# Six of eight branch-gate tiles ahead of the GLU, two of them kept in the states' tile

## What was changed

Gates 4 and 5 of the branch are computed directly behind gates 0 to 3, ahead of the GLU. Their sigmoids are kept in `Xc1`, the second of the states' tiles: in the first three blocks both in its two halves, in the last block one in each `Xc` tile. ScalarE waits for the scan's last states before it writes them, and the copy of the next block's second states into `Xc1` waits for the gates' last product. The branch output then runs over tiles 0 to 5, with the next block's state inputs behind tile 3 as before; gates 6 and 7 keep their place in front of their own `so` tile. The weight loads and the PSUM banks follow the new order.

```diff
+EARLY = 6
@@ mixing_items
-        yield from tiles(b, "gs", range(4))
+        yield from tiles(b, "gs", range(EARLY))
         yield from tiles(b, "glu", range(4))
-        yield from tiles(b, "so", range(4))
-        for i in range(4, 8):
+        yield from tiles(b, "so", range(EARLY))
+        for i in range(EARLY, 8):
             yield from tiles(b, "gs", [i])
             yield from tiles(b, "so", [i])
@@ bank_table
-        for kind, idx in (("gs", range(4)), ("glu", range(4)), ("so", range(4))):
+        for kind, idx in (("gs", range(EARLY)), ("glu", range(4)), ("so", range(EARLY))):
             order += [(b, kind, i, si) for i in idx for si in range(len(subs_of(b)))]
-        order += [(b, kind, i, si) for i in range(4, 8) for kind in ("gs", "so") for si in range(len(subs_of(b)))]
+        order += [(b, kind, i, si) for i in range(EARLY, 8) for kind in ("gs", "so") for si in range(len(subs_of(b)))]
@@ tiles
+        xc_flat = [Xc[i][:, :, :].rearrange("p a b -> p (a b)") for i in range(2)]
+        GS1 = {b: [xc_flat[1][:, 0:512], xc_flat[1][:, 512:1024]] if b < 3 else xc_flat for b in range(4)}
@@ SyncE: copies of the cast weights, in the order of the loads (block 0 of layer 0)
-                        keep(("ga0", "ga1", "ga2", "ga3", "ao0", "ao1", "gs0", "gs1", "glu"))
+                        keep(("ga0", "ga1", "ga2", "ga3", "ao0", "ao1", "gs0", "gs1", "gs2", "glu"))
...
-                        keep(("so0", "gs2", "so1", "gs3"))
+                        keep(("so0", "so1", "gs3"))
@@ TensorE: block
-                for i in range(4):
+                for i in range(EARLY):
                     if i % 2 == 0:
                         Wg = weights(8)
                     gate(i)
...
                 if b < 3:
                     ssm_x(b + 1, 0)
+                Ws = weights(4)
                 for i in range(4, 8):
-                    if i % 2 == 0:
-                        Wg = weights(8)
-                    gate(i)
-                    if i == 4:
-                        Ws = weights(4)
+                    if i >= EARLY:
+                        if i == EARLY:
+                            Wg = weights(8)
+                        gate(i)
                     branch(i)
@@ ScalarE: states
+                if gi == 1 and g > 0:
+                    w.wait_ge(mixs_done, n.at("gs"))
                 copy(Xc[gi % 2][:, :, :], PSUM[:, 6:8, :]).then_inc(xev_done, 1)
@@ ScalarE: block
-                for i in range(4):
+                for i in range(EARLY):
+                    if i == 4:
+                        w.wait_ge(h_done, 4 * (g + 1))
                     for si, (o, wd) in enumerate(subs):
                         n.up("gs")
                         w.wait_ge(mm_done, num("gs", i, si))
-                        act.activation(out=GS0[i][:, o:o + wd], in_=PSUM[:, BANK[b, "gs", i, si], 0:wd], func=AF.Sigmoid,
+                        act.activation(out=(GS0[i] if i < 4 else GS1[b][i - 4])[:, o:o + wd], in_=PSUM[:, BANK[b, "gs", i, si], 0:wd], func=AF.Sigmoid,
                                        bias=p_col(P_BG, l, 16, 8 + i)).then_inc(gs_out, 1)
...
-                for i in range(4, 8):
+                for i in range(EARLY, 8):
@@ VectorE: block
-                        gate = GS0[i][:, o:o + wd] if i < 4 else SG[x % 2][:, 0:wd]
+                        if i < EARLY:
+                            gate = (GS0[i] if i < 4 else GS1[b][i - 4])[:, o:o + wd]
+                        else:
+                            gate = SG[x % 2][:, 0:wd]
```

## The program it belongs to

```python
z = rmsnorm(x) @ w_in            # q | k | v | u (512 channels) | gate logits (2 x 1024)
attn = sliding_window_attention(q, k, v)                  # (.., 512)
y = gelu(Re(C h) + D*u)          # h: diagonal complex SSM scanned over u
ssm = y * sigmoid(y @ w_glu + b_glu)                      # (.., 512), "the branch"
g_attn, g_ssm = split(sigmoid(g + b_gate))                # (.., 1024) each
mixed = g_attn * (attn @ w_attn_o) + g_ssm * (ssm @ w_ssm_o)
x = x + mixed @ w_out
x = x + relu(rmsnorm(x) @ w_up)**2 @ w_down
```

## The kernel as it stood

| | before |
|---|---|
| median time of 3 runs | 2267.91 us (lowest 2266.86) |
| the profiled execution's own time | 2271.48 us |
| span of its slowest core (cores 2257.2 to 2270.2) | 2270.2 us |
| TensorE matmuls busy | 1847.6 us (81%) |
| VectorE busy | 1206.1 us (53%) |
| ScalarE busy | 694.3 us (31%) |
| GpSimd busy | 697.6 us (31%) |
| share of TensorE on the chain that ended last | 64% |

### Profiler output for the unedited kernel

The page is one execution under the profiler, slowest core; times in us unless marked ns, Lnnn a source line. Parts: engine busy times, 40 slices in busy tenths (PEclk is TensorE's granted clock), DMA queues, the critical chain, the costliest instruction groups (busy, mean ns, idle before and its releaser), DMA issues.

```text
span 2270.2 us, 33760 instructions; the slowest of 8 cores (2257.2 to 2270.2 us)
## 1 busy us (share of the span) xinstructions
PE 1847.6 (81%) x10736; PEld 1020.9 (45%) x10878; DVE 1206.1 (53%) x2249; ACT 694.3 (31%) x1185; POOL 697.6 (31%) x959
## 2 busy tenths in 40 slices
PE   0358788887676889999998788888767689999998
PEld 0144343444452445555554334344445245555554
DVE  2948485855533456573444858584553344444444
ACT  1224454443223211111224545443422221111111
POOL 2700414150221236743333040414022123333332
PEclk9758899998888999999999799999888799999999
DMA  8434744333341115544212243433334012222224
GB/s 201 135 73 81 178 123 130 94 105 100 81 96 44 34 18 80 95 79 74 53 38 67 71 116 110 124 109 105 100 81 102 19 27 36 37 37 37 37 38 153
DMA packets 82890, 188.19 MB, mean 83 GB/s; under 512 B 32544, under 2 KB 35360, under 8 KB 82528
## 3 DMA queue, kind: packets, MB, share of 16 engines
q0 software_dynamic: 43568, 143.85, 28.7%
q1 hardware_dynamic: 39152, 42.18, 6.0%
HBM read 214.96 MB, written 36.73 MB: 111 GB/s over the span
## 4 chain that ended last, share of the span: by engine, by line
PE 64%; DVE 15%; issue 6%; ACT 6%; DMA 3%; SPq 3%; POOLq 1%; POOL 1%; DVEq 0%; ACTq 0%; another core or an unknown queue 0%
PE PS L621 57%; DVE a_R L1300 2%; DMA a_UY<-a_UP 1%; SPq L567 1%; DVE b_XN L1303 1%; DVE XN L1303 1%; ACT SQ L1012 1%; DMA ident<-c_ident 1%; PE PS L631 1%; POOLq L483 1%; DVE a_Ma L1300 1%; PE PS L730 1%; DVE a_Xc L1503 1%; DVE a_GA L1300 1%; DVE a_Y L1303 1%
## 5 line engine op out<-in xcount | busy, mean ns | idle before, releaser
L1300 DVE TENSOR_TENSOR X<-X,PS 128x512 f32<-128x512 f32 (+2 forms) x720 | 425.0, 594 | 488.5 <-PE PS L621 478.7
L621 PE MATMUL PS<-XN,wr 128*128 128x512 bf16 (+2 forms) x2463 | 515.4, 363 | 98.8 <-DVE XN L1303 35.9
L621 PE MATMUL PS<-b_H,wr 128*128 128x512 bf16 (+1 forms) x2516 | 479.8, 348 | 41.1 <-DVE X L1300 38.5
L1971 POOL TENSOR_TENSOR b_H<-b_R 128x512 bf16<-128x512 bf16 (+1 forms) x320 | 293.1, 919 | 639.1 <-ACT b_R L1242 638.2
L1242 ACT ACTIVATE b_R<-PS 128x512 bf16<-128x512 f32 (+1 forms) x320 | 167.1, 522 | 799.9 <-PE PS L621 770.1
L621 PEld LDWEIGHTS PS<-XN,wr 128*128 128x128 bf16 x2512 | 251.2, 102 | 327.6 <-issue 125.1
L621 PE MATMUL PS<-b_XN,wr 128*128 128x512 bf16 (+1 forms) x2028 | 359.0, 335 | 16.0 <-DVE b_XN L1303 14.4
L621 PEld LDWEIGHTS PS<-b_H,wr 128*128 128x128 bf16 x2560 | 250.0, 99 | 260.0 <-issue 58.3
L621 PEld LDWEIGHTS PS<-b_XN,wr 128*128 128x128 bf16 x2048 | 201.5, 99 | 167.1 <-issue 21.7
L1860 POOL DMA_DIRECT2D wr<-wab x154 | 83.2, 542 | 541.8 <-PE PS L621 418.4
L621 PE MATMUL PS<-a_GA,wr 128*128 128x512 bf16 (+2 forms) x626 | 129.6, 359 | 5.9 <-POOL a_GA L1951 3.9
(11 more groups left out here) (204 smaller groups left out, 1889.4 us busy)
## 6 DMA issues: line engine op xcount, KB each, us to landing
wr<-wab POOLq DMA_DIRECT2D x154, 512.0 KB, 4.2
wr<-wf POOLq DMA_DIRECT2D x64, 512.0 KB, 7.2
wr<-wa POOLq DMA_DIRECT2D x22, 512.0 KB, 9.2
wab<-wr SPq DMA_DIRECT2D x22, 512.0 KB, 8.5
wab<-wa POOLq DMA_DIRECT2D x22, 512.0 KB, 6.0
yt<-X SPq DMA_DIRECT2D x3, 2048.0 KB, 8.0
X<-xt SPq DMA_DIRECT2D x2, 2048.0 KB, 20.5
X<-xt SPq DMA_DIRECT2D x1, 2304.0 KB, 30.3
```

Of the source, the lines that this page charges most:

```text
L621: mm = pe.matmul(out, lhsT=lh, rhs=rh, start=(i == 0), stop=(i == m))
L1300: return dve.tensor_tensor(out=out, in0=a, in1=b, op=o)
L1971: pool.tensor_tensor(out=B["H%d" % (x % 2)][:, j, 0:wd], in0=R[:, 0:wd], in1=R[:, 0:wd], op=ALU.mult).then_inc(hf_done, 1)
```

## A guess before measuring

The prediction took a chain of engine waits, not one engine, as the bound. 8 us from the first three blocks of both layers plus 6.6 from the last blocks, about 14 off 2268, gave 2254 us, range 2240 to 2266.

## Timing with the edit

The edit saved 0.86% of the run time.

| | before | after |
|---|---|---|
| median time | 2267.91 us | 2249.34 us (2247.05 to 2251.65, 4 runs) |
| ratio to before, 95% interval | | 0.9914 [0.9897, 0.9932] |
| the profiled execution's own time | 2271.48 us | 2247.05 us |
| span of its slowest core | 2270.2 us | 2245.8 us |
| TensorE matmuls busy | 1847.6 us | 1850.3 us |

The change took 18.6 us (0.8%) off; by the ratio's interval it is 15 to 23 us. In some executions the cores of one die show a lower granted clock and take several per cent longer; all times compared here are of executions without that.

What follows compares the result with a forecast made beforehand.

Steps and rivals of the forecast that it cites:

- how much the first three tails can shrink: Tails behind the next block's state inputs, first three blocks of both layers: VectorE's free time, 12.2 us, counted as 8 us.
- the sum of 12.2: VectorE's free time in the first three tails, capped at 3.8 us a block: 6.1 us a layer, 12.2 in both.
- The last blocks: Tail of each layer's last block, without next-block work and with GpSimd busy 10.40 of 15.30 us: 3.3 us each, 6.6 in all.
- The upper bound: Two gate tiles, 3.8 us a block, move from the tail into the wait before the GLU: at most 30 us.
- The state inputs stayed nearly where they were: First three blocks: the turning by DMA ends when it did, so the next block's state inputs do not move.
- The feared cost: Next block's states wait for the gates' last reader, 2 us in each of six blocks: about 2280 us; chance of slower 0.02.

## Afterwards

### Why the prediction fell short, and which step failed

**The main cause.** The kernel became 18.6 us faster because the work of two gate tiles of TensorE left the tail of each block, which is the stretch from the next block's first state inputs to its first output product (in the last block, from the first branch output on). The tails became 18.2 us shorter, by marks in the traces of all eight cores: 11.0 us in the first three blocks of the two layers, 7.2 us in the two last blocks. Two runs separate this from the filled wait. With seven eighths of the moved products left out, so that the tails were as short but the wait was not filled, the kernel took 2250.1 us, as the changed kernel's 2249.3. With the wait filled by idle matmuls and the tails left as they were, it took 2267.0 us against 2266.2.

**The step that failed: how much the first three tails can shrink.** The forecast took the time that VectorE left idle in each tail, 6.1 us a layer and 12.2 in both, and struck a third off, to 8 us, because VectorE's steps wait on GpSimd and ScalarE in between. The six tails shrank by 11.0 us; these 3 us are most of the difference between the forecast of 14 and the measured 18.6. The third was not there to be taken off, but the base was not the right measure either. In the first two blocks of both layers VectorE's last branch product, counted from the first state input, came only 0.2 to 0.6 us earlier, and GpSimd's last addition at most 0.3 us earlier, while the tails got 1.6 to 2.4 us shorter. These tails end with the next block's norm, whose logarithm waits for the last addition. Before the change TensorE was late, and the logarithm started 1.35 to 1.45 us after that addition; now it starts 0.09 us after it, on every core. So the gain there was TensorE's lag behind the additions, not VectorE's idle time.

**That the sum of 12.2 lies near 11.0 is luck in part.** Block by block the forecast gave 0.7, 3.8 and 1.6 us. Measured were 1.6, 2.4 and 0.1 us in layer 0 and 1.6, 1.8 and 3.5 us in layer 1.

**What VectorE and GpSimd hold back was tested.** With GpSimd's additions cut to 64 of 512 columns in the first three blocks, the tails of the changed kernel were 29.3 us shorter than those of the kernel before with the same cut, against 18.2 us in the uncut pair. In the kernel before, the same cut left the tails as they were.

**The last blocks: right.** The forecast counted 3.3 us each, 6.6 in both. The traces show 3.6 us each, 7.2 in both. With the change in the last blocks alone the kernel became 0.2 to 7.7 us faster by its interval, and the two stretches were 3.5 and 3.6 us shorter.

**The upper bound was too generous.** The forecast let 3.8 us move into the wait for the turned output in each of eight blocks, 30 us in all, without asking how long each wait was. In four of the eight it was only 1.7 to 2.9 us. What doesn't fit makes TensorE late for the GLU: in the second blocks of the two layers by 1.8 and 2.3 us in the changed kernel, counted from the block's first output product. There the way from the GLU to the state inputs got 1.1 and 1.2 us shorter, mostly by a shorter wait for the turned `u`, and gave back about half of it; so this hardly showed in the total.

**The state inputs stayed nearly where they were: right.** The forecast had them wait for the turning as before. From a block's first output product to the next block's state inputs the changed kernel takes 3.4 us less, in sum over six such stretches (medians of the eight cores' traces), against 18.2 us in the tails behind them.

**VectorE's busy time was itself swollen by GpSimd.** In block 0 the same work of VectorE, from the first product with the new states to the last branch product, lasts 9.75 us beside full additions (253.41 to 263.16) and 7.10 us beside short ones (253.07 to 260.17), with VectorE busy for 9.65 and 6.99 us of it. Read as work, the longer time looks like a floor; part of it was waiting inside the instruction. The Trainium skill, "SBUF — State Buffer", section "Who interferes with whom", says that a VectorE instruction with two SBUF inputs contends with a GpSimd instruction that reads SBUF, since its second input comes through the shared read interface. The trace agrees: the steps with two SBUF inputs that began beside an addition were longer (the first scan took 2.17 us against 1.33), while the branch products, which read one input from PSUM, took 0.66 to 0.69 us in both.

**The feared cost did not come.** The strongest way to the other side was that the next block's states would wait for the gates' last reader, 2 us in each of six blocks. In all six the copy of these states starts 3.3 to 4.9 us after VectorE's last branch product (medians of the eight cores), behind the next block's norm, so it came later in any case.

**The clock adds nothing on balance.** This was a theory formed after the result: the GLU ran faster with less idle time ahead of it. It did. From the GLU's first matmul to the next mark the eight stretches sum to 86.9 us before, 79.7 after the change, and 79.0 with the wait filled by matmuls that go nowhere. But that last kernel was no faster, ratio 0.9995 [0.9971, 1.002]: its filling made TensorE 2.3 and 2.5 us later at the GLU of the second blocks, where the wait was too short for it. The interval leaves room for 6.6 us faster to 4.5 us slower.

**What stays open.** With the additions cut, the tails give 29.3 us, but the time between the two cut kernels is 18.3 us, no more than between the uncut ones. So 11 us more off the tails brought nothing at the end, and the tails' sum is not a price of the change to the microsecond. By the marks 6.1 us are handed back between the tails, 5.2 of them ahead of the second and third blocks' tails, where the moved tiles don't fit in the wait. What hands back the rest was not found; the runs' spread and the differences between cores are as large.

### What to carry to other kernels

To price work that moves from a busy stretch into an idle one, measure each idle stretch by itself: here four of eight were shorter than what was to go in, and their sum hid it. For the stretch that it leaves, look for the instruction of another engine that the next stage waits for last, and see how far the engine with the work lags behind it. That lag, here 1.4 us, is about what the move can gain there. The other engine's idle time is a poor measure of it, and its busy time can hold waiting. Filling an idle wait gains nothing unless the filling comes out of a stretch in which that engine sets the time: the same wait filled with idle matmuls was worth nothing that the runs could show.

### What the runs showed of the hardware that was not expected

A VectorE step can take almost twice its time while GpSimd adds beside it. A scan of 512 columns with full additions beside it (changed kernel) and with short ones, first and second of block 0:

```profile
258.69 2.17 DVE L1514 TENSOR_TENSOR_SCAN a_Xc<-MAGT,a_Ma 128x512 bf16<-128x512 f32 x1
...
261.36 1.21 DVE L1514 TENSOR_TENSOR_SCAN a_Xc<-MAGT,a_Ma 128x512 bf16<-128x512 f32 x1
```
```profile
256.55 1.33 DVE L1514 TENSOR_TENSOR_SCAN a_Xc<-MAGT,a_Ma 128x512 bf16<-128x512 f32 x1
...
258.38 1.21 DVE L1514 TENSOR_TENSOR_SCAN a_Xc<-MAGT,a_Ma 128x512 bf16<-128x512 f32 x1
```

The same instruction takes 2.17 or 1.21 us by whether an addition (1.14 us, from 258.64) had begun just before it: 2.17 - 1.21 = 0.96 us of waiting that the trace shows as busy time.

It goes the other way too. An addition of 64 columns took 0.29 us when it began just before the first of the two scans with short additions, and 1.09 us when it began 0.22 us after the second:

```profile
256.50 0.29 POOL L1966 TENSOR_TENSOR a_GA<-a_GA,a_RSq 128x64 bf16<-128x64 bf16 x1 [0.27 <-DVE a_RSq L1311]
...
258.60 1.09 POOL L1966 TENSOR_TENSOR a_GA<-a_GA,a_RSq 128x64 bf16<-128x64 bf16 x1 [1.81 <-DVE a_RSq L1311]
```

The low clock wanders. In the first block of layer 1 it fell to 0.57 for the GLU behind a wait of 4.37 us; with that wait filled, and 0.58 us of it left, the GLU had the full clock, and after the next waits (1.9 us and 2.1 us) the tail had 0.61 on the profiled core. The Trainium skill, "TensorE: Matmul & The Clock Gate", section "HAM oscillation — how this bites in real kernels", describes such waits for a DMA that throttle TensorE each time anew. The trace agrees for the GLU, and adds that removing one of these waits can hand the low clock to the next stretch.
